# Norm weight moved into ScalarE's copy of turned tokens at the two feed-forward openings

**Profiler page.** How to read it: one execution, slowest core, us unless ns; L and a number is a source line. 1 busy time by engine, 2 the same in 40 slices (tenths; PEclk the granted TensorE clock), 3 DMA queues, 4 the chain that set the end, 5 groups by cost and what they waited for, 6 DMA issues and landing times.

```text
span 2842.7 us, 41239 instructions
## 1 busy us (share of the span) xinstructions
PE 2806.7 (99%) x16498; PEld 2303.0 (81%) x16498; DVE 1751.1 (62%) x2801; ACT 1147.7 (40%) x1681; POOL 1369.7 (48%) x690
## 2 busy tenths in 40 slices
PE   9999999999999999999999999999999999999998
PEld 8877888888888877777887888888888788888886
DVE  8848685555468776555536665532455766648876
ACT  4334354443433334443445554423233533433331
POOL 4554359977758662111211111212223699847774
PEclk9999999999999999999999999999999999999999
DMA  6351303333245322112111111125330244453441
GB/s 224 91 159 52 108 16 105 107 108 107 101 174 188 105 77 82 53 53 67 46 39 54 61 60 60 61 82 194 109 142 23 78 152 163 155 215 120 155 153 70
DMA packets 114318, 296.09 MB, mean 104 GB/s; under 512 B 14544, under 2 KB 23168, under 8 KB 114112
## 3 DMA queue, kind: packets, MB, share of 16 engines
q1 hardware_dynamic: 114128, 293.46, 30.5%
HBM read 216.61 MB, written 76.81 MB: 103 GB/s over the span
## 4 chain that ended last, share of the span: by engine, by line
PE 90%; DVE 5%; POOL 2%; ACT 1%; issue 1%; DMA 1%; SPq 0%; DVEq 0%; ACTq 0%; POOLq 0%
PE PS L525 30%; PE PS L970 25%; PE PS L1128 4%; PE PS L1127 4%; PE PS L1129 4%; PE PS L574 3%; PE PS L576 3%; PE PS L575 3%; PE PS L1251 1%; PE PS L1281 1%; PE PS L1384 1%; PE PS L1149 1%; PE PS L1147 1%; PE PS L1148 1%; PE PS L866 1%
## 5 line engine op out<-in xcount | busy, mean ns | idle before, releaser
L3297 POOL TENSOR_TENSOR WL<-WR,WH 128x1024 fp32r<-128x1024 f32 x236 | 584.9, 2483 | 1127.6 <-ACT WH L1519 1127.4
L1519 ACT ACTIVATE WH<-WR 128x1024 fp32r<-128x1024 f32 x237 | 248.7, 1054 | 281.5 <-POOL WR L3337 141.5
L525 PE MATMUL PS<-XH,WH 128*128 128x512 f32 x1040 | 339.2, 407 | 0.0
L525 PE MATMUL PS<-XL,WH 128*128 128x512 f32 x1040 | 323.4, 392 | 0.9 <-issue 0.9
L525 PE MATMUL PS<-XH,WL 128*128 128x512 f32 x1040 | 321.7, 390 | 0.0
L970 PE MATMUL PS<-XH,WH 128*128 128x512 f32 x624 | 244.7, 392 | 5.0 <-DVE XL L2640 5.0
L970 PE MATMUL PS<-XH,WL 128*128 128x512 f32 x624 | 244.2, 391 | 0.0
L970 PE MATMUL PS<-XL,WH 128*128 128x512 f32 x624 | 244.0, 391 | 0.0
L525 PEld LDWEIGHTS PS<-XH,WL 128*128 128x128 f32 x1040 | 195.5, 188 | 44.5 <-issue 1.1
L525 PEld LDWEIGHTS PS<-XL,WH 128*128 128x128 f32 x1040 | 195.6, 188 | 42.7
L2855 DVE TENSOR_TENSOR XF<-XF,PS 128x512 f32<-128x512 f32 x280 | 185.2, 681 | 66.7 <-PE PS L1129 66.5
(11 more groups left out here) (418 smaller groups left out, 5927.7 us busy)
## 6 DMA issues: line engine op xcount, KB each, us to landing
WR<-in_weights SPq DMA_DIRECT2D x201, 512.0 KB, 3.5
HR<-hsum SPq DMA_DIRECT2D x70, 512.0 KB, 3.7
hsum<-CT SPq DMA_DIRECT2D x40, 512.0 KB, 3.1
DW<-in_weights SPq DMA_DIRECT2D x40, 512.0 KB, 6.3
hsum<-CT SPq DMA_DIRECT2D x40, 256.0 KB, 2.4
gates<-EG SPq DMA_DIRECT2D x18, 512.0 KB, 5.1
EI<-gates SPq DMA_DIRECT2D x18, 512.0 KB, 5.0
hbuf<-CT SPq DMA_DIRECT2D x14, 512.0 KB, 3.2
```

Source lines behind the costliest of these rows:

```text
L525: last = e.matmul(PS[:, u.b + h, :], w, x[:, k, 512 * h:512 * h + 512], start=k == 0 and w is w1 and x is xh, stop=k == nk - 1 and w is w2)
L1519: e.activation(WH[:, v % NSPL, :], raw_at(r), ACT.Copy).then_inc(w_hi, 1)
L3297: e.tensor_tensor(WL[:, v % NSPL, :], raw_at(r), WH[:, v % NSPL, :].bitcast(F), ALU.subtract).then_inc(w_lo, 1)
```

**Timings so far.**

- time, median of 3: 2845.54 us (2841.61 to 2845.82)
- the profiled execution: 2844.49 us, span 2842.7 us
- TensorE matmul (PE) busy: 2806.7 us, 99%
- VectorE (DVE) busy: 1751.1 us, 62%
- ScalarE (ACT) busy: 1147.7 us, 40%
- GpSimd (POOL) busy: 1369.7 us, 48%
- chain that ended last: PE 90%, DVE 5%, POOL 2%
- PE's longest wait in sum: line 970 for DVE line 2640: 5.0 us, 2 times
- granted TensorE clock, 405.7 to 408.7 us and 2221.3 to 2224.3 us: 0.55 and 0.60
- granted TensorE clock, 384.6 to 405.7 us: 1.00
- POOL's product with the norm weight (line 3351), one of 20: 2379 to 2415 ns

**Task.**

```python
def layer_norm(x, g, b):
    x32 = x.astype(jnp.float32)
    mu = jnp.mean(x32, axis=-1, keepdims=True)
    xc = x32 - mu
    var = jnp.mean(jnp.square(xc), axis=-1, keepdims=True)
    y = xc * lax.rsqrt(var + LN_EPS) * g.astype(jnp.float32) + b.astype(jnp.float32)
    return y.astype(x.dtype)

# first block
x = layer_norm(DEEPNORM_ALPHA * x + mix, ln1_g[l], ln1_b[l])
ffn = conv_ffn(x, ffn_w_up[l], ffn_conv_w[l], ffn_conv_b[l], ffn_w_down[l])
x = layer_norm(DEEPNORM_ALPHA * x + ffn, ln2_g[l], ln2_b[l])
# second block
x = layer_norm_2(ALPHA * x + mix, ln1_w[l], ln1_b[l])
hmid = jnp.square(jax.nn.relu(x @ w_up[l]))
x = layer_norm_2(ALPHA * x + hmid @ w_down[l], ln2_w[l], ln2_b[l])
```

**Change tried.** The norm weight is no longer in XF when pairs are turned ahead of a feed-forward part ("x1" and "x3"): ScalarE's copy out of PSUM applies it as its scale, from 24 new columns of `cols`. TensorE waits for ScalarE's normalisation alone. VectorE's two products with the weight are gone. GpSimd makes all eight, each behind the turn that reads the tile: pairs 0 and 1 in the projection, pairs 2 and 3 in the opening, in `pool_ffn`. ScalarE's normalisation of the last two blocks comes after its copies of pair 2, not amid them. Pair 3 is turned in the middle of the second plain unit, 12 matmuls earlier and still ahead of A1.

```diff
@@ pe_turn_pair
-                if n == 0:
+                if n == 0 and name == "x2":
                     e.wait_ge(ln_g, ln_of[name] + 2 * p + 2)
+                elif n == 0:
+                    e.wait_ge(ln_sc, ln_of[name] + 2 * p + 2)
@@ pe_up
                 pe_product(e, u, w[0], block_of(upper, early), stop=False)
+                if n:
+                    pe_turn_pair(e, source, 3)
                 pe_product(e, u, w[1], block_of(lower, early), start=False)
-            pe_turn_pair(e, source, 3)
             v1, banks = opened(1)
@@ act_turn_rows
-            b = C_LNB + ln_of[name]
+            b, g = C_LNB + ln_of[name], C_LNG + ln_of[name]
...
                     t = e.activation(raw[j // 4][:, j % 4, c], PS[:, u.b, 256 * a:256 * a + 256], ACT.Identity,
-                                     bias=cols[:, b + j:b + j + 1])
+                                     bias=cols[:, b + j:b + j + 1], scale=cols[:, g + j:g + j + 1])
@@ act_project_out
-            act_turn_rows(e, name, 2, lambda: act_scale(e, name, 3))
+            act_turn_rows(e, name, 2)
+            act_scale(e, name, 3)
             act_turn_rows(e, name, 3, lambda: act_cut(e, u.units - 1))
@@ act_up
             act_cut_to(e, at + 4)
+            e.wait_ge(ln_g, ln_of["x3" if f else "x1"] + 8)
@@ dve_turn_rows
-            if between:
-                between()
@@ dve_project_out
-            dve_turn_rows(e, name, 2, lambda: [dve_gain(e, name, t) for t in (6, 7)])
+            dve_turn_rows(e, name, 2)
             dve_turn_rows(e, name, 3)
-        def dve_gain(e, name, t):
-            e.wait_ge(ln_sc, ln_of[name] + t + 1)
-            e.wait_ge(ln_in, 4 * ln_of[name] + 32)
-            e.tensor_tensor(XF[:, t, :], XF[:, t, :], LNG[:, :], ALU.mult).then_inc(ln_g, 1)
@@ GpSimd
+        def pool_turned_gain(e, name, p):
+            u = lots[name, p, turn_order(name, p)[3]]
+            e.wait_ge(u.full, u.nfull)
+            e.wait_ge(ln_in, 4 * ln_of[name] + 32)
+            for t in (2 * p, 2 * p + 1):
+                e.tensor_tensor(XF[:, t, :], XF[:, t, :], LNG[:, :], ALU.mult).then_inc(ln_g, 1)
@@ pool_bias
+            e.wait_ge(ln_g, ln_of[name] + 8)
@@ pool_project_out
                 pool_cut(e, u.units - (2 if i == 7 else 0))
-                if i in (1, 3, 5):
-                    pool_gain(e, name, i - 1)
-                    pool_gain(e, name, i)
+                if i in (5, 6):
+                    pool_turned_gain(e, name, i - 5)
             pool_cut(e, u.units)
@@ pool_ffn
+            pool_cut_to(e, pair_at[name, 1] + 1)
+            for p in (2, 3):
+                pool_turned_gain(e, source, p)
             pool_cut_to(e, pair_at[name, 1] + 3)
```

More of the change, by code:

```diff
@@ L23 @@
 BLOCKS = ((0,), (0, 64))
-C_CONVW, C_CONVB, C_GLUB, C_GAIN, C_LB, C_BG, C_NW, C_LNB, C_GN, C_N = 0, 66, 88, 92, 96, 100, 102, 105, 129, 133
+C_CONVW, C_CONVB, C_GLUB, C_GAIN, C_LB, C_BG, C_NW, C_LNB, C_GN, C_LNG, C_N = 0, 66, 88, 92, 96, 100, 102, 105, 129, 133, 157
 R_COS, R_SIN, R_MASK, R_QXI, R_ZETA, R_G128, R_N = 0, 256, 512, 1024, 1280, 1284, 1286
@@ L2624, in dve_turn_pair, with dve_turn_rows @@
                 t.then_inc(u.drained, 1)
-        def dve_turn_rows(e, name, p, between=None):
+        def dve_turn_rows(e, name, p):
             f = ("x1", "x3").index(name)
@@ L4048, in layout @@
         cols[:, C_LNB + 8 * n:C_LNB + 8 * n + 8] = inp[name][0].reshape(8, 128).T
+    for n, name in enumerate(("ln1_g", "ln2_g", "ln1_w_2")):
+        cols[:, C_LNG + 8 * n:C_LNG + 8 * n + 8] = inp[name][0].reshape(8, 128).T
     d["cols"] = cols
```

**Forecast.** PE was taken to bound both openings: 3.9 us gained at the first stall, about 7 lost at G and 1.7 to slow matmuls, about 5 per opening. Two make 10 us slower: 2855.5 us, between 2848.5 and 2862.

**Outcome.** The kernel now needs 0.51% more time.

The changed kernel takes 2860.03 us (median of 6 runs, 2856.88 to 2860.62); the kernel before took 2845.09 us (6 runs). The ratio is 1.0051, with a 95% interval from 1.0041 to 1.0061: 14.9 us by the medians, 0.5% slower. The profiled execution has a span of 2858.8 us.

A forecast was written before the change was run, and what follows sets the result against it.

The forecast's parts named there:

- GpSimd and VectorE take turns: SBUF products at both openings: the engines alternate one instruction at a time; alone one costs VectorE about 1.2, GpSimd 2.3 us.
- The fourth weight cut would end at 429.0 to 430.3 us: Opening, GpSimd: five instructions at 2.3 us after the third cut, a VectorE one of 1.15 ahead of four or five.
- some 7 us late for TensorE: TensorE at G, which needs the fourth cut: G could begin at 422.5 us, so TensorE stalls about 7 us.
- The third cut would end 2.1 us sooner: GpSimd's third weight cut in the opening: ended at 414.96 us before, should now end near 412.9.
- Slow matmuls behind the stall, 1.7 us: TensorE behind the new stall at G: slow matmuls cost about 1.7 us more, so A7 ends 5 us later.
- The shorter first stall is worth 3.9 us an opening: TensorE's stall from 402.78 us: shrinks to some 0.4 us, probably without slow matmuls; 3.9 of its 4.35 us gained.
- VectorE's low cut of pair 3: Opening, VectorE: with its two weight products removed, the low cut lands about 2.2 us sooner, at 403.4.
- The sum: Both openings together: A7 ends 5 us later in each, 2 x 5 = 10 us slower, 2855.5 us.
- Nothing is won back: Rest of the kernel: TensorE is busy throughout, so none of the openings' loss is recovered.
- the other pairs' products stay hidden: GpSimd's weight products for the pairs other than the four late ones: they add no time.

**Why the prediction was right in its mechanism, and low in its size.**

The main cause: at each feed-forward opening GpSimd makes four products of 128x1024 with the norm weight between the third and the fourth cut of the weights, and TensorE waits for the fourth. In the changed kernel that wait is 6.65 us, twice, and the matmuls behind it, 14 in the first opening and 11 in the second, run at a spacing of 0.427 us in place of 0.227. With those four products narrowed to 16 columns the changed kernel took 2845.93 us in place of 2860.03, no longer than the kernel before (ratio 1.000, 0.9991 to 1.001). Without these products 14.1 of the 14.9 us of loss are gone.

Step by step:

- **GpSimd and VectorE take turns (predicted; shown).** The prediction read from one overlapping pair of instructions that products with both inputs in SBUF exclude one another on the two engines. The four GpSimd products take 13.35 us, 3.34 each, where one alone takes 2.4. With the same four products moved into 8.9 us in which GpSimd had been idle, four VectorE instructions took 3.4 us each and the next one 1.22, and the kernel took 2866.93 us: idle time of GpSimd is not free time while VectorE is on the path. The Trainium skill, "SBUF — State Buffer", section "SBUF: two separate sides", calls the shared port pair "an exclusive lock, not a bandwidth split", and counts a VectorE instruction with two SBUF inputs among those that contend with a GpSimd one that reads SBUF. The trace agrees: undisturbed, such instructions follow each other every 1.14 us on VectorE and every 2.35 on GpSimd, together 3.5, and here they came every 3.3 to 3.4 on either engine. The trace adds that with both queues full the turns alternate one by one, and that a VectorE addition with one operand from PSUM took its usual 0.68 us while a GpSimd product was under way.
- **The fourth weight cut would end at 429.0 to 430.3 us, some 7 us late for TensorE (predicted).** TensorE got it at 431.6 us. The times of this trace are 0.46 us later than those of the trace before from ahead of the opening on, so this is 431.2 there; G could have begun at 424.4 and not at 422.5 as predicted, and TensorE lost 6.8 us from matmul to matmul. The length of the stall was right; both its ends lay later than said. (The prediction's terms for the later end add to 430.2, not 430.3.)
- **The third cut would end 2.1 us sooner (predicted; it ended 0.5 sooner).** It ended at 414.95 us against 414.96, or 414.5 with the 0.46 us taken off. VectorE was rid of 4.55 us of products with the weight, but with the same 0.46 us taken off it came to its cut of pair 2 1.8 us later (390.07 us against 388.26), then waited 0.9 us for ScalarE and lost 1.2 us more in turns with GpSimd. TensorE began the opening 1.39 us late, so its first stall shrank partly because TensorE itself was late. This late start is the term that the prediction put at nothing. One part of it is ScalarE's copies out of PSUM, taken to cost the same with a scale: one takes 0.556 us against 0.466, and 16 of them lie on the chain of pairs 0 and 1. With the scale left out the opening starts 0.9 us sooner; that kernel took 2856.88 us, 3.2 less than the changed one, with intervals that overlap. The Trainium skill, "ScalarE: Activation LUTs", section "What ACT_TABLE_LOAD costs", has each pointer operand of an ACTIVATE add about 93 ns; the traces show 90. The rest, about 0.5 us, goes with GpSimd's products for pair 0, which moved behind the turn and there meet VectorE's cuts of that pair (two cuts in 4.50 us against 2.20 and 1.23 with a gap); this part was read from the traces and not tried alone.
- **Slow matmuls behind the stall, 1.7 us (predicted); 2.85 and 2.3 us measured.** The prediction took over the price of the stall before, where ten matmuls were slow after 2.50 us of idle time. Here 14 were in the first opening and 11 in the second. The longer idle time does not explain it: with the scale left out, 9 and 11 were slow behind a stall of the same length, at 1.9 and 2.4 us. What sets the number stays open.
- **The shorter first stall is worth 3.9 us an opening (predicted); it measured 3.4 up to G, counted from the late start, and so 2.05 net of it.** VectorE's low cut of pair 3 was to land 2.2 us sooner and landed 0.5 sooner (405.15 us, with the 0.46 taken off, against 405.61); most of what is left of the gain is that no matmuls ran slow behind it. Alone only part of it would have been kept. In the kernel before with VectorE's two products narrowed, the stall fell from 2.50 to 0.90 us without slow matmuls and G began 3.2 us sooner, but the seventh product of the group, A7, then waited 2.15 us (0.79 in the second opening) for a VectorE addition, and the kernel gained only 2.2 us (ratio 0.9991, 0.9981 to 1.0001). The same wait took 2.19 us in the changed kernel without its four late products. Under the larger stall at G it is hidden.
- **The sum.** Predicted per opening: 0 - 3.9 + 7 + 1.7, about 5. Measured in the first opening: 1.4 - 3.4 + 6.8 + 2.85, that is 7.6; in the second, 7.0. So 10 us were predicted and 14.9 measured, about 2.4 us short per opening: the late start and the longer slow stretch are the terms that were too small.
- **Nothing is won back (predicted; shown), and the other pairs' products stay hidden (predicted; not quite).** The spans differ by 16.1 us, of which 14.6 lie in the two openings and 1.5 outside: none of the loss comes back. But the products for pair 0 are not hidden: about 0.5 us of the late start goes with them.

Moving the products behind the fourth cut does not help (2863.45 us): in the first opening TensorE then waits 7.1 us in three pieces, at A7, at the first product of the next pair and at one behind it, and the last two pieces come from the products. Whether they would be free late in the up projection was not tried: there the kernel already uses the buffer of the norm weight for something else.

**What to carry to other kernels.**

Where GpSimd works on SBUF operands and VectorE has instructions with both inputs in SBUF, add the two engines' instructions into one queue: moved from VectorE to GpSimd, such a product took 2.35 us of the queue in place of 1.14, even in GpSimd's own idle time. A gap that TensorE waits out can cost more than the gap: where the clock fell behind one, the slow matmuls added 1.4 to 2.9 us in these traces. Before counting a removed stall as gain, look for the next wait of the same stage: here an addition over 20 us later took back all but 0.7 us of the 3.2 won in the first opening and about a third in the second. And when work moves to another place, ask what it meets there: the products of the first pair, moved behind its turn, met VectorE's cuts of that pair.

**What the hardware showed that was not expected.**

Idle time alone does not say whether TensorE's clock falls. At about 165 us of the span, far ahead of the openings, TensorE waits for a GpSimd instruction. The trace of the changed kernel and that of the changed kernel with its late products narrowed run the same instructions up to there, and have nearly the same idle time:

```profile
165.57 0.30 PE L600 MATMUL PS<-ident,QKC 128*128 128x128 f32 x1 [2.32 <-POOL KZ L3451]
```

```profile
164.83 0.30 PE L600 MATMUL PS<-ident,QKC 128*128 128x128 f32 x1 [2.30 <-POOL KZ L3451]
```

Behind the first the granted clock stayed at 1.00 (165.60 to 168.60 us); behind the second, with no more idle time, it was 0.50, the 1.2 GHz level, from 165.90 to 168.90 us. The waits of A7 point the same way: after 2.19 us (the changed kernel with its late products narrowed) TensorE resumed at 1.00 and fell to 0.50 1.3 us later; after 2.15 us (the kernel before with two products narrowed) it stayed at 1.00.

```profile
430.50:431.50 1.00, 1.00 (x5) 0.82 (x6) 0.47 (x1) 0.92 (x2) 0.92 (x2) 1.00 0.00 0
432.00:434.60 2.60, 2.60 (x7) 1.97 (x6) 1.33 (x3) 1.70 (x3) 0.49 (x1) 0.50 0.59 203
```

```profile
428.20:431.00 2.80, 2.80 (x12) 2.30 (x13) 1.83 (x2) 1.32 (x3) 1.94 (x2) 1.00 0.09 38
```

Nor does it say how long the slow stretch is. With the four products in GpSimd's idle time, three of TensorE's stalls had 4.66, 4.71 and 4.63 us of idle time, and 9, 14 and 6 matmuls were slow behind them.
